# A hybrid attention and convolution layer on eight cores: adaLN modulation sums respread, first attention inputs loaded in the projection

**Profile.** How to read it: one execution, slowest core, us unless ns; L and a number is a source line. 1 busy time by engine, 2 the same in 40 slices (tenths; PEclk the granted TensorE clock), 3 DMA queues, 4 the chain that set the end, 5 groups by cost and what they waited for, 6 DMA issues and landing times. The chain is left out here.

```text
span 2691.1 us, 55273 instructions; the slowest of 8 cores (2667.6 to 2691.1 us)
## 1 busy us (share of the span) xinstructions
PE 2202.3 (82%) x18771; PEld 1448.6 (54%) x18771; DVE 1170.8 (44%) x2790; ACT 1257.7 (47%) x1942; POOL 807.1 (30%) x689
## 2 busy tenths in 40 slices
PE   7584574896677878888888873899999999999998
PEld 7232232443445545555555542666666666666665
DVE  0242342552864644443423111555555555555554
ACT  1242252543456768888888851322322322323232
POOL 2478665111543523322222221122111111111111
PEclk9887896997789999999999986999999999999999
DMA  7733224203388642020201019011100000000000
GB/s 206 154 124 110 82 92 76 89 28 79 72 144 152 118 86 75 33 67 25 67 17 56 17 65 324 4 43 42 44 33 33 33 33 33 32 33 32 33 17 32
DMA packets 62780, 190.69 MB, mean 71 GB/s; under 512 B 10384, under 2 KB 34328, under 8 KB 59352
## 3 DMA queue, kind: packets, MB, share of 16 engines
q1 hardware_dynamic: 54320, 157.27, 17.8%
q0 software_dynamic: 8192, 29.89, 7.9%
HBM read 172.99 MB, written 61.60 MB: 87 GB/s over the span
## 5 line engine op out<-in xcount | busy, mean ns | idle before, releaser
L880 ACT ACTIVATE m_PT<-m_slot 128x1024 bf16<-128x1024 f32 (+2 forms) x768 | 723.2, 976 | 198.2 <-PE m_sum L817 53.6
L1183 ACT ACTIVATE f_A<-f_ring,pv 128x256 f32<-128x256 f32 x352 | 166.6, 473 | 714.1 <-PE f_ring L1147 714.1
L1151 PE MATMUL f_ring<-f_hT,f_wf 128*128 128x256 bf16 x2816 | 369.0, 273 | 49.3 <-DVE f_act L1224 42.7
L1147 PE MATMUL f_ring<-f_hT,f_wf 128*128 128x258 bf16 x2816 | 372.7, 274 | 22.6 <-DVE f_act L1224 18.1
L786 PE MATMUL m_slot<-m_qS,m_ksT 128*128 128x512 bf16 (+3 forms) x1152 | 333.1, 364 | 60.2 <-ACT m_PT L880 43.7
L1215 DVE SCALAR_TENSOR_TENSOR f_t<-f_ring,pv,f_A 128x256 f32<-128x256 f32 x352 | 170.1, 483 | 465.3 <-ACT f_A L1183 465.3
L1132 PE MATMUL f_down<-f_wf,f_act 128*128 128x512 bf16 x1408 | 355.7, 379 | 0.0
L1147 PEld LDWEIGHTS f_ring<-f_hT,f_wf 128*128 128x128 bf16 x2816 | 271.4, 98 | 132.6 <-issue 41.0
L817 PEld LDWEIGHTS m_sum<-w_V,m_PT 128*128 128x128 bf16 x5424 | 259.6, 99 | 153.3 <-issue 40.0
L1151 PEld LDWEIGHTS f_ring<-f_hT,f_wf 128*128 128x128 bf16 x2816 | 269.5, 98 | 104.8 <-issue 67.5
L1254 POOL TENSOR_TENSOR f_x1t<-f_x1t,f_tmpd 128x512 f32<-128x512 f32 x64 | 79.8, 1271 | 815.4 <-DVE f_tmpd L1206 815.4
(11 more groups left out here) (172 smaller groups left out, 2825.8 us busy)
## 6 DMA issues: line engine op xcount, KB each, us to landing
p_wr<-w_ada SPq DMA_DIRECT2D x8, 2304.0 KB, 11.8
w_ffn_scratch<-w_ffn POOLq DMA_DIRECT2D x22, 768.0 KB, 13.6
f_wf<-w_ffn_scratch SPq DMA_DIRECT2D x22, 768.0 KB, 24.8
p_xs<-x SPq DMA_DIRECT2D x32, 512.0 KB, 13.6
m_xr<-x SPq DMA_DIRECT2D x32, 512.0 KB, 10.2
out<-m_xr SPq DMA_DIRECT2D x32, 512.0 KB, 2.9
f_x1t<-out SPq DMA_DIRECT2D x16, 1024.0 KB, 4.9
out<-f_x1t SPq DMA_DIRECT2D x16, 1024.0 KB, 4.0
```

The source lines that it names most:

```text
L880: E.activation(out=PT[p % 3][:, 0:n], in_=slot[p % len(SLOTB)][:, 0:n], func=AF.Exp).then_inc(s_exp, 1)
L1147: m = E.matmul(out=b[:, 0:TBF + 2], lhsT=wg(c, kc), rhs=hT[:, kc, :], start=(kc == 0), stop=(kc == 7))
L1151: m = E.matmul(out=b[:, 0:TBF], lhsT=wu(c, kc), rhs=hT[:, kc, 2:TBF + 2], start=(kc == 0), stop=(kc == 7))
L1183: E.activation(out=A0[k % 3][:], in_=ring[place["G", fb, c] % 4][:, 0:TBF], func=AF.Identity, scale=fw(0, c)).then_inc(s_A, 1)
```

**Timings so far.**

| | before |
|---|---|
| median of 3 runs | 2692.0 us (2690.43 to 2693.53) |
| span of the profiled execution, slowest core (core 7) | 2691.1 us |
| spans of the 8 cores | 2667.6 to 2691.1 us |
| TensorE busy | 2202.3 us (82%) |
| ScalarE busy | 1257.7 us (47%) |
| VectorE busy | 1170.8 us (44%) |
| GpSimd busy | 807.1 us (30%) |
| GpSimd, the multiplications of the sums (L643), 128x512 f32 | 56 of 1619 ns mean |
| GpSimd, the additions of the sums (L645) | 56 of 1282 ns mean |
| GpSimd, normalised rows (L632), 128x1024 | 32 of 2888 ns mean |
| VectorE, convolution step of 128x512 f32 (L573) | 750 to 1015 ns |
| VectorE idle for the GpSimd copy of the halo (L665), 150 to 480 us | 56.3 us in 3 waits |
| VectorE idle at `p_cv` with a GpSimd halo copy behind it, same stretch | 37.0 us in 1 wait |

**Reference program.**

```python
mod = jax.nn.silu(c) @ w_ada[l] + b_ada[l]
sh1, sc1, g1, sh2, sc2, g2 = jnp.split(mod[:, None, :], 6, axis=-1)
h = rms_norm(x, norm1_g[l]) * (1.0 + sc1) + sh1
proj = h @ w_in[l]
# q, three pairs of k and v, gates, gate_b, gate_c, xin
q, kc_raw, vc_raw, ks, vs, kw, vw, g_logit, gate_b, gate_c, xin = jnp.split(proj, split_at, axis=-1)
...
attn = nsa_mixer(q, kc, vc, ks, to_kv(vs), kw, to_kv(vw), gates)
conv = gate_b * causal_dwconv(gate_c * xin, conv_mix_w[l])
mixed = jnp.concatenate([group_rms_norm(attn, attn_out_g[l], N_HEADS),
                         group_rms_norm(conv, conv_out_g[l], CONV_GROUPS)], axis=-1)
x = x + g1 * (mixed @ w_out[l])
h2 = rms_norm(x, norm2_g[l]) * (1.0 + sc2) + sh2
g_pre = causal_dwconv(h2 @ w_ffn_gate[l], conv_ffn_w[l])
x = x + g2 * ((jax.nn.silu(g_pre) * (h2 @ w_ffn_up[l])) @ w_ffn_down[l])
```

**Change tried.** It has six parts. The eight later sums are spread over blocks 1 to 6; those with an even number stay on GpSimd and those with an odd number are made on VectorE, in eight steps between its other work. The copy of the halo goes from GpSimd to the end of VectorE's work for the last convolution slot of a block. The first modulation takes the vector as stationary operand and the weights as moving one, and sixteen small products turn the row into columns. The casting loads of the convolution, q and v weights wait for the third piece of `w_ada` instead of the fourth. The masks, the first block of q and the first block of the window keys are made or loaded during the projection, in memory of the projection's input rows; the keys are loaded block by block in the attention. The temporary `t1` is gone (the convolution is built in `cv`), and the channel layer's weights have one semaphore for two chunks.

```diff
-A_SLOTS = {19: 0, 21: 1}
+ADA_BLOCK = [1, 1, 2, 3, 4, 4, 5, 6]
+def ada_read_by(tb):
+    return sum(b + 2 <= tb for b in ADA_BLOCK)
+def ada_at(tb, j):
+    return [i for i, b in enumerate(ADA_BLOCK) if b + 1 == tb and 5 + 2 * (i % 2) == j]
...
+            early = sbw("early", [128, 4, D])
+            qA0 = early[0:68, 0:2, :].bitcast(BF16)...
+            kwT = early[0:68, 2:4, :].bitcast(BF16)...rearrange("p (r g t) -> p r g t", r=3, g=2)
...
-                xs = [sb(f"xs{i}", [128, D]) for i in range(4)]
+                xs = [early[:, i, :] for i in range(4)]
...
 # SyncE, projection
-                        for pc in range(2, 6):
-                            if pc < 6:
-                                E.wait_ge(s_wamm, pc - 1)
-                            E.dma_start(out=wa[pc % 2][:, 0:8 if pc < 4 else 9, :], in_=wada_d[:, pc, ...])...
+                        for pc in range(2, 4):
+                            E.wait_ge(s_wamm, pc - 1)
+                            E.dma_start(out=wa[pc % 2][:, 0:8, :], in_=wada_d[:, pc, 0:4096]).then_inc(s_wa[pc % 2], 16)
...
                                 if m == 5 and tb + 2 < NTB:
                                     for s in range(4):
                                         E.wait_ge(s_xn, 4 * (tb + 1) + s + 1)
-                                        E.dma_start(out=xs[s][:], in_=x_t[4 * (tb + 2) + s]).then_inc(s_xs[s], 16)
-                                if m in (4, 8) and 2 * tb + (m == 8) + 6 < 12:
-                                    pc = 2 * tb + (m == 8) + 6
-                                    E.wait_ge(s_ada, pc - 5)
-                                    E.dma_start(out=wa[pc % 2], in_=wada_d[:, pc, :]).then_inc(s_wa[pc % 2], 16)
+                                        E.dma_start(out=xs[s], in_=x_t[4 * (tb + 2) + s]).then_inc(s_xs[s], 16)
+                                for i in range(8):
+                                    if ADA_BLOCK[i] == tb + 1 and m == (4, 8)[i % 2]:
+                                        if i < 2:
+                                            E.wait_ge(s_wamm, 3 + i)
+                                        else:
+                                            E.wait_ge(s_ada[i % 2], i // 2)
+                                        E.dma_start(out=wa[i % 2], in_=wada_d[:, 4 + i, :]).then_inc(s_wa[i % 2], 16)
+                            if tb == NTB - 1:
+                                E.wait_ge(s_xn, 4 * NTB)
+                                ...
+                                E.dma_start(out=qA0[0:64, :, :], in_=q_v[:, :, 0:TB]).then_inc(s_qa[0], 16)
+                                E.dma_start(out=qA0[64:68, :, :], in_=qaug_v[:, :, 0:TB]).then_inc(s_qa[0], 16)
+                                for g in range(2):
+                                    E.dma_start(out=kwT[0:64, 0, g, :], ...).then_inc(s_kw[0], 16)
+                                    E.dma_start(out=kwT[64:68, 0, g, :], in_=kaug_s[:, 0:TB]).then_inc(s_kw[0], 16)
...
 # TensorE, first modulation
                         for pc in range(4):
                             E.wait_ge(s_wa[pc % 2], 16 * (pc // 2 + 1))
-                            for cc in range(4):
-                                for kc in range(8):
-                                    m = E.matmul(out=mps[:, pc * 4 + cc, :], lhsT=wa[pc % 2][:, kc, cc * 128:(cc + 1) * 128],
-                                                 rhs=scv[:, kc, :], start=(kc == 0), stop=(kc == 7))
+                            for kc in range(8):
+                                m = E.matmul(out=bank(2 + pc)[0:2, :], lhsT=scv[:, kc, :], rhs=wa[pc % 2][:, kc, :], start=(kc == 0), stop=(kc == 7))
                             m.then_inc(s_wamm, 1)
                         E.wait_ge(s_const, 2)
+                        for pc in range(4):
+                            E.wait_ge(s_mrow, pc + 1)
+                            for cc in range(4):
+                                m = E.matmul(out=mps[:, pc * 4 + cc, :], lhsT=mrow[0:1, pc, cc * 128:(cc + 1) * 128], rhs=ones_f[0:1, 0:2],
+                                             start=True, stop=True)
+                        m.then_inc(s_mcol, 1)
...
 # VectorE, projection
+                        def ada_step(i, kc):
+                            if kc == 0:
+                                E.wait_ge(s_wa[1], 16 * (i // 2 + 3))
+                                if i >= 3:
+                                    E.wait_ge(s_adm, i - 1)
+                            else:
+                                E.wait_ge(s_adstep, kc + 7 * (i // 2))
+                            add = wa[1][:, 8, :] if kc == 0 else ada[1][:]
+                            m = E.scalar_tensor_tensor(out=ada[1][:], in0=wa[1][:, kc, :], scalar=sc[:, 2 * kc:2 * kc + 1], in1=add, op0=ALU.mult, op1=ALU.add)
...
-                                if 1 <= tb <= 4 and j - 1 in A_SLOTS:
-                                    ada_read(2 * (tb - 1) + A_SLOTS[j - 1])
+                                for a in ada_at(tb, j - 1):
+                                    ada_read(a)
+                                for a in range(1, 8, 2):
+                                    if ADA_BLOCK[a] == tb and j >= 9 and j % 2 == 1:
+                                        ada_step(a, (j - 9) // 2)
...
+                                    if i == 3 and tb + 1 < NTB:
+                                        E.tensor_copy(out=u[:, :, 0:2], in_=u[:, :, TB:TB + 2]).then_inc(s_halo, 1)
...
 # GpSimd, projection
-                        E.wait_ge(s_wa[1], 32)
+                        E.wait_ge(s_wa[0], 32)
...
+                        E.dma_start(out=kaug_s, in_=kaug_d).then_inc(s_kaugs, 16)
+                        # the three masks Lc, Ldiag, Lfar, moved here from the attention
...
                         for tb in range(NTB):
-                            if tb > 0:
-                                E.wait_ge(s_cvd, 4 * tb)
-                                E.tensor_copy(out=u[:, :, 0:2], in_=u[:, :, TB:TB + 2]).then_inc(s_halo, 1)
                             if tb + 1 < NTB:
                                 normed_x(tb + 1)
-                            if tb < 4:
-                                ada_sum(2 * tb)
-                                ada_sum(2 * tb + 1)
+                            for i in range(0, 8, 2):
+                                if ADA_BLOCK[i] == tb:
+                                    ada_sum(i)
...
 # SyncE, attention
-                        load_qA(0)
-                        for g in range(2):
-                            E.dma_start(out=kwT[0:64, g, :], in_=k_s[1][g * 64:(g + 1) * 64, :]).then_inc(s_kw, 16)
...
-                        for g in range(2):
-                            E.dma_start(out=ksT[0:64, g, :], in_=k_s[0][g * 64:(g + 1) * 64, :]).then_inc(s_ks, 16)
+                        load_ks(0)
...
                             if tb + 1 < NTB:
+                                load_ks(tb + 1)
+                                load_kw(tb + 1)
                                 load_qA(tb + 1)
```

More of the change, by code:

```diff
@@ L207, in build_program @@
             gates = sbw("gates", [128, 32, 24])
+            Lc = sbw("Lc", [128, 2048], BF16); Ldiag = sbw("Ldiag", [128, 128], BF16); Lfar = sbw("Lfar", [128, 128], BF16)
+            early = sbw("early", [128, 4, D])
+            qA0 = early[0:68, 0:2, :].bitcast(BF16).rearrange("p a n -> p (a n)").rearrange("p (h t) -> p h t", h=8)
+            kwT = early[0:68, 2:4, :].bitcast(BF16).rearrange("p a n -> p (a n)")[:, 0:3 * 2 * TB].rearrange("p (r g t) -> p r g t", r=3, g=2)
+            s_qa = [sem("m_qA0_in"), sem("m_qA1_in")]
+            s_kw = [sem(f"m_kw{i}_in") for i in range(3)]
+            s_masks = sem("m_masks")
             s_spill = [sem(f"p_spill{i}") for i in range(4)]
@@ L310, in _ @@
                                         E.wait_ge(s_xn, 4 * (tb + 1) + s + 1)
-                                        E.dma_start(out=xs[s][:], in_=x_t[4 * (tb + 2) + s]).then_inc(s_xs[s], 16)
-                                if m in (4, 8) and 2 * tb + (m == 8) + 6 < 12:
-                                    pc = 2 * tb + (m == 8) + 6
-                                    E.wait_ge(s_ada, pc - 5)
-                                    E.dma_start(out=wa[pc % 2], in_=wada_d[:, pc, :]).then_inc(s_wa[pc % 2], 16)
+                                        E.dma_start(out=xs[s], in_=x_t[4 * (tb + 2) + s]).then_inc(s_xs[s], 16)
[8 more added lines that the diff above has]
+                                E.wait_ge(s_xn, 4 * NTB)
+                                E.wait_ge(s_qaugs, 16)
+                                E.wait_ge(s_kaugs, 16)
+                                for i in range(4):
+                                    E.wait_ge(s_spill[i], 16 * NNM // 4 + 16)
+                                E.dma_start(out=qA0[0:64, :, :], in_=q_v[:, :, 0:TB]).then_inc(s_qa[0], 16)
+                                E.dma_start(out=qA0[64:68, :, :], in_=qaug_v[:, :, 0:TB]).then_inc(s_qa[0], 16)
```

(64 more changed lines are left out.)

81 lines of the change are left out of this document (37 added, 44 removed).

**After the run.** The edit saved 4.7% of the run time.

The changed kernel takes 2570.6 us (median of 4 runs), and the kernel before 2692.8 us beside it. The ratio is 0.9533, 95% interval 0.9514 to 0.9552, so the change is faster by 4.7%. The profiled execution spans 2572.6 us, on core 2.

A forecast was written before the change was run, and what follows sets the result against it. TensorE has the most work but stands still behind other queues in the projection and at the attention's entry; 118 + 28 + 13 - 6 - 14 - 1 = 138 us gained, hence 2554 us, range 2524 to 2592 us.

The forecast's parts named there:

- the entry to the attention: Before the attention's first products: the 18.8 us wait for the keys mostly vanishes, less an earlier wait for other loads; 13 us gained.
- the blocks: Projection: four blocks of 87, 85, 51 and 96 us hold 123 us over 49 us each; 118 us counted as gained.
- the start: Before block 1: tiny products become bound by weights landing, later weight pieces leave block 1's rows; 28 of about 35 us counted.
- the three stalls of 34 us: Projection, three blocks: VectorE waits for the halo copy behind two GpSimd sums, some 23 us; predicted to go.
- VectorE's steps: Projection: four sums added on VectorE, eight steps of about 0.75 us each, 24 us in all, mostly idle time; 6 us cost.
- SyncE's late rows: Blocks 1 and 4: SyncE waits for a GpSimd sum before issuing the next rows, a 2.3 MB piece ahead; 14 us cost.
- the selected branch: Attention entry: this branch would wait sooner for its own loads, leaving 13 us of the 18.8 us wait for the keys.
- The channel layer's pair semaphores: Channel layer: the pair semaphores for its weights cost 1 us.
- Attention and channel layer keep their pace: Stages after the entry to the attention: no change of pace, apart from 1 us for the channel layer's semaphores.

**Why the prediction was right, and where it was wrong.**

The prediction was 2554 us, from a sum of 138 us, with a range of 2524 to 2592 us. The kernel took 2570.6 us, faster by 122 us in the medians, so the direction and the range held. Of its large terms, the entry to the attention had the right size, the blocks and the start were mis-sized, and one statement of cause and one assumption were wrong.

**The main cause of the outcome is that the modulation's sums no longer pile up on GpSimd, two in each of four blocks.** In the projection, the stretch from the first norm sum of block 1 to the last of block 7 fell from 455 to 378 us on the same core, 77 us. The start gave 39 us and the entry to the attention 13 us. No run made the spreading of the sums alone. That it is the cause rests on the runs that exclude the halo copy, and on the trace before, where each stall ends at work that had waited for a sum.

**Cause of the stalls: wrong for two of the three, and the cure wrong for all three.** The prediction put the three stalls of 34 us to the copy of the convolution's halo, which stood behind the sums on GpSimd, and the gain to its move to VectorE. With that copy moved alone the kernel took 2691.1 us, ratio to the kernel before 0.9990 (0.9965 to 1.0016), and all three stalls stayed. With the copy put back on GpSimd in the changed kernel it took 2573.9 us, ratio 0.9549 where the change has 0.9533 (0.9514 to 0.9552), and the stretch of the blocks 378.0 us against 378.1 us. Three things hung on the end of a sum: the halo, the normed rows of the next block, and SyncE's queue, which waits for a sum before it loads the next `w_ada` piece and has the next rows' loads behind that wait. Taking away one of the three leaves the others. The sums also filled more of GpSimd's time than the 23 us each of the prediction: one took 25.6 us, and the first of block 1 began only when GpSimd had waited 23.0 us for TensorE's product with ones. The rows of the kernel before show TensorE waiting for ScalarE in the first two stalls. The prediction took that for VectorE's wait for the halo, but ScalarE had itself waited 30.8 and 32.0 us for the DMA of the rows, which SyncE had asked for only after a sum. In the third stall the halo copy did come last (VectorE waited 39.1 us for it); with the copy moved, TensorE waited 34.2 us there for the normed rows instead. The spreading of the sums acts on all three gates at once, though SyncE's stays in two blocks (next paragraph). Its second half, every other sum on VectorE, costs little there (a block with a VectorE sum alone took 50.0 us, one without sums 49.4 us in the kernel before).

**Size of the blocks: 98 us forecast (118 less 6 for VectorE's steps and 14 for SyncE's late rows), 77 us measured.** The late rows in blocks 1 and 4, where SyncE still waits for a sum before it loads the next rows, were foreseen as a mechanism, at 14 us. They cost more: with the rows' loads put ahead of the wait, the same stretch of that core took 351.5 instead of 378.1 us, so the term is 27 us. TensorE's two visible waits there, 12.4 and 9.6 us, are 22 us of it. With the waits gone the granted clock of the four blocks was 0.97 to 1.00, where it had been 0.91 to 0.95. What is left over 49.4 us a block is 3.6 to 4.0 us in each of the four blocks with a GpSimd sum (53.0 to 53.4 us), where the prediction had put its 6 us on VectorE's steps. In such blocks VectorE's own steps get longer, as the last section shows; no run isolates this.

**Start: 28 us forecast, 39 us measured** (block 1 begins at 129.9 instead of 169.2 us on the same core). With the old form of the first modulation's product alone the changed kernel began block 1 12.8 us later and took 2583.8 us, by the ratios (0.9587 against 0.9533) 15 us more. The remaining 26 us lie in block 0: from its first product to the first norm sum of block 1 it took 59.7 instead of 89.6 us, and 19.3 us of this is TensorE's wait for the rows of block 1, which is gone. Ahead of block 0 the other parts of the change cost 4 us. They were not taken apart.

**Entry to the attention: 13 us forecast, 13.4 us measured.** The size was right, its parts were not quite. The wait of 18.8 us for the keys fell to one of 4.3 us on TensorE's own sequencer. The prediction took some 6 us off for the selected branch, which would wait sooner for its loads. That wait did not come: from the first product of the attention to the first selected one it took 38.8 us, and 38.3 us before.

**The channel layer's pair semaphores: 1 us forecast.** The stretch from its first gate product to the end took 1043.2 us on core 7, and 1046.7 us before, so no cost is visible.

**"Attention and channel layer keep their pace": right in the mean of the cores, wrong for the core that sets the time.** From the first selected product to the first gate product of the channel layer the eight cores took 930 us in the mean before and 933 us after, but their spread grew from 922 to 942 us to 917 to 953 us. On core 7 the terms add up to 138 us, the forecast sum, though by misses that cancel: that is luck. Core 2 is now the slowest, 19.4 us behind it. Five of the eight cores wait 12 to 15 us for q, or 14 us for the convolution rows, in blocks 2 and 3 of the attention; they took 936 to 953 us, and the three without such a wait 917 to 920 us. With the 22 casting transfers of the channel layer's weights moved to blocks 3 to 5, no core has such a wait, and the kernel took 2547.9 us, by the ratios (0.9463 against 0.9533) 19 us less. With only the order of the loads changed (q ahead of the keys) the wait went to the convolution rows instead. So the cause is the load of casting transfers, not the place of one load. Core 7 waited for q too (12.3 us), so the wait alone does not put core 2 behind it; that part stays open. Waits for the convolution rows, on three cores and of 4 to 13 us, were in the kernel before. Whether the earlier start or the loading of the keys block by block made the waits longer, no run tells.

The Trainium skill, page "DMA: Bandwidth & Descriptors", section "Issuing engines are not separate DMA queues", says that transfers issued by different engines run on the same 16 DMA engines and interleave. The runs agree: casts issued by GpSimd delayed loads issued by SyncE, and the wait was gone where the DMA share from 660 to 760 us, on the slowest core of each kernel, fell from 0.78 to 0.22.

**What to carry to other kernels.**

When an engine waits for an engine, ask that engine's waits as well, until one ends at work that runs: the last link, and not the first plausible one, is the cause. Before a gain is booked for moving one waiter out of a queue, list everything else that waits for the same event, the DMA-issuing engine's queue included, where a wait for one buffer holds back every load behind it. With eight cores, count a change on the core that will be slowest afterwards: here core 7 gained 138 us and the slowest core 118.5 us, and in the stage behind it loads were held up on some cores and not on others.

**What the runs showed of the hardware.**

- Float32 weights of 2 MB against a vector took TensorE 13.7 us a piece as the stationary operand (32 products with two moving columns) and 7.0 us as the moving one (8 products of 512 columns, 0.88 us each at full clock). A bf16 product of 512 columns took 0.23 us (16 in 3.61 us), a ratio of 3.9. The Trainium skill, page "FP8 and Floating Point Precision", section "TensorE Precision Notes", says that a true float32 product takes four passes; the ratio agrees.
- VectorE's float32 steps in SBUF are longer beside a float32 sum of GpSimd. VectorE's sum steps of 128x512 took 0.74 us in block 3, without a GpSimd sum, and 0.73 to 1.10 us in block 1, beside one; VectorE's timeline of the changed kernel on core 7:

```profile
150.68 1.06 DVE L608 SCALAR_TENSOR_TENSOR p_ada<-p_wr,p_siluc,p_ada 128x512 f32<-128x512 f32 x1
152.97 1.08 DVE L608 SCALAR_TENSOR_TENSOR p_ada<-p_wr,p_siluc,p_ada 128x512 f32<-128x512 f32 x1
...
272.79 0.74 DVE L608 SCALAR_TENSOR_TENSOR p_ada<-p_wr,p_siluc,p_ada 128x512 f32<-128x512 f32 x1
```

- The Trainium skill, page "SBUF — State Buffer", section "Terms", says that VectorE and GpSimd share one pair of SBUF ports, and that the one that does not hold it is blocked. The longer steps agree with it; no run here takes the port apart from other causes.
- Eight cores with the same work drifted apart by 55 us, of which 35 us (917 to 953 us) arose between the first selected product and the channel layer's first gate product, on cores that began this stretch within 15 us of each other.
